# Scaling of w_gate and w_up pieces moved from GpSimd to ScalarE in the first half's steps

### What does this kernel compute?

```python
def layer(x):                                     # cut to what matters
    xn = rmsnorm(x, norm_mix)
    u, gate, q, k, v = project_in(xn, w_in)       # 1024 -> 5 x 512
    uc = causal_depthwise_conv(u, prev, conv_w, conv_b)        # width 4
    r = sigmoid(block_diag(uc, lru_w_a) + lru_b_a)
    i = sigmoid(block_diag(uc, lru_w_x) + lru_b_x)
    a = exp(-8 * r * softplus(-lam))
    h = scan(h * a + sqrt(1 - a * a) * (i * uc))  # over 8192 positions
    y_lru = h * gelu(gate)
    y_att = dilated_attention(q, k, v)            # windows 128, 512, 2048
    x = x + merge_groups(y_lru, y_att, g_lru, g_attn, w_out)
    xn = rmsnorm(x, norm_ffn)
    return x + (silu(xn @ w_gate) * (xn @ w_up)) @ w_down      # 1024 x 2816
```

### Which lines change?

ScalarE multiplies the 48 pieces of `w_gate` and `w_up` by the gain, two of them behind the decay of each of the four groups in steps 2 to 7. GpSimd still issues their loads and stores, now behind a semaphore of ScalarE (`act_w`), and still scales the pieces of `w_in` and `w_out` itself. Order and number of the transfers are the same.

```diff
+        def act_piece(act, i):
+
+            if not NP1 <= i < NP2:
+                return
+            w, kc, t = PIECES[i]
+            cn = 768 if t == 2 else 1024
+            act.wait_ge(*cvf_in[i % 3].at(i))
+            if i >= NP1 + 2:
+                act.wait_ge(*cvb_out[i % 2].at(i - 2))
+            act.activation(out=cv_b[i % 2][:, 0:cn], in_=cv_f[i % 3][:, 0:cn], func=AF.Copy, scale=g_ffn[:, kc:kc + 1]).then_inc(*act_w.on(i))
+
         def act_halo(act, n):
...
             act_tanh(act, n, 0)
             act_decay(act, n, 0)
+            act_piece(act, 8 * n + 0)
+            act_piece(act, 8 * n + 1)
             act_sq_x(act, n + 1, 2)
             act_ucb(act, n, 1)
             out_of(("k", 2), ("k", 3))
             act_tanh(act, n, 1)
             act_decay(act, n, 1)
+            act_piece(act, 8 * n + 2)
+            act_piece(act, 8 * n + 3)
             out_of(("v", 0))
             act_sq_x(act, n + 1, 3)
             act_ucb(act, n, 2)
             act_tanh(act, n, 2)
             out_of(("v", 1))
             act_decay(act, n, 2)
+            act_piece(act, 8 * n + 4)
+            act_piece(act, 8 * n + 5)
             act_ucb(act, n, 3)
             out_of(("v", 2))
             act_tanh(act, n, 3)
             out_of(("v", 3))
             act_decay(act, n, 3)
+            act_piece(act, 8 * n + 6)
+            act_piece(act, 8 * n + 7)
             act.preload_act_table_set("sqrt_and_others")
             for c in range(4):
                 act_root(act, n, c)
...
@@ pool_load
-                if i >= NP1 + 3:
+                if i >= NP2 + 3:
                     pool.wait_ge(*pool_w.at(i - 3))
+                elif i >= NP1 + 3:
+                    pool.wait_ge(*act_w.at(i - 3))
...
@@ pool_piece
-                pool.wait_ge(*cvf_in[i % 3].at(i))
-                if i >= NP1 + 2:
-                    pool.wait_ge(*cvb_out[b].at(i - 2))
-                pool.tensor_scalar(out=cv_b[b][:, 0:cn], in0=cv_f[i % 3][:, 0:cn], scalar1=g_ffn[:, kc:kc + 1], scalar2=1.0, op0=ALU.mult, op1=ALU.mult).then_inc(*pool_w.on(i))
-                pool.wait_ge(*pool_w.at(i))
+                pool.wait_ge(*act_w.at(i))
                 pool.dma_start(out=(wg_s if p[0] == "g" else wu_s)[8 * t:8 * t + cn // 128, :, kc, :].rearrange("f p n -> p f n"),
                                in_=cv_b[b][:, 0:cn].rearrange("p (f n) -> p f n", n=128)).then_inc(*cvb_out[b].on(i))
             pool_load(pool, i + 3)
```

More of the change, by code:

```diff
@@ L336, in emit @@
         lru_out, conv_out = sig("lru_out", 16), sig("conv_out", 16)
-        dve_setup, act_setup, pool_w = sig("dve_setup"), sig("act_setup"), sig("pool_w")
+        dve_setup, act_setup, pool_w, act_w = sig("dve_setup"), sig("act_setup"), sig("pool_w"), sig("act_w")
         act_ssq, pool_rstd, dve_norm, pe_xT = sig("act_ssq"), sig("pool_rstd"), sig("dve_norm"), sig("pe_xT")
```

### What did one profiled run look like?

One profiled execution on the slowest core, in us unless ns is written; L12 is line 12 of the kernel. 1 busy time (PEld: TensorE's weight loads), 2 busy tenths in 40 slices (PEclk: granted clock), 3 DMA queues, 4 the chain that ended last, 5 costly groups with the idle time before them and its releaser, 6 DMA issues.

```text
span 2417.1 us, 39323 instructions; the slowest of 8 cores (2405.0 to 2417.1 us)
## 1 busy us (share of the span) xinstructions
PE 1925.1 (80%) x12526; PEld 958.3 (40%) x12734; DVE 1189.7 (49%) x1823; ACT 996.0 (41%) x1486; POOL 500.3 (21%) x731
## 2 busy tenths in 40 slices
PE   0445677569978998998899899989988998598744
PEld 0212233344444444444444444444444444344422
DVE  1778877545355434545553554445444535522121
ACT  2665665442534345353424434452534244232120
POOL 3546654420011000101110111012011101301210
PEclk9757888759999999999999999999999999898766
DMA  6556785394624652563365247425634652565536
GB/s 142 173 157 189 213 290 171 97 131 157 181 73 145 188 148 70 188 187 87 126 201 170 62 145 232 125 84 180 208 92 118 198 149 62 175 198 171 170 111 215
DMA packets 173296, 373.18 MB, mean 154 GB/s; under 512 B 29382, under 2 KB 35398, under 8 KB 173098
## 3 DMA queue, kind: packets, MB, share of 16 engines
q1 hardware_dynamic: 142666, 282.96, 38.9%
q0 software_dynamic: 30432, 87.71, 12.7%
HBM read 324.79 MB, written 57.32 MB: 158 GB/s over the span
## 4 chain that ended last, share of the span: by engine, by line
PE 63%; DVE 14%; ACT 8%; issue 8%; DMA 3%; SPq 2%; POOL 1%; DVEq 0%; ACTq 0%; POOLq 0%
PE psum L825 25%; PE psum L852 12%; PE psum L654 8%; PE psum L766 4%; PE psum L646 4%; ACT mem_g L1237 3%; DVE mem_w L1360 3%; PE psum L729 3%; DVE mem_w L1390 2%; PE psum L704 2%; DVE mem_g L1559 2%; DVE mem_g L1444 1%; PE psum L907 1%; PE psum L725 1%; DMA mem_r<-wu_s 1%
## 5 line engine op out<-in xcount | busy, mean ns | idle before, releaser
L825 PE MATMUL psum<-mem_g,mem_r 128*128 128x512 bf16 (+1 forms) x3104 | 627.4, 356 | 25.1 <-DMA mem_r<-wu_s 10.8
L825 PEld LDWEIGHTS psum<-mem_g,mem_r 128*128 128x128 bf16 x3168 | 286.8, 99 | 349.8 <-issue 24.6
L1237 ACT ACTIVATE mem_g<-psum 128x1024 bf16<-128x1024 f32 x224 | 229.2, 1023 | 353.6 <-PE psum L704 211.8
L852 PE MATMUL psum<-mem_r,mem_g 128*128 128x512 bf16 (+1 forms) x1365 | 350.1, 396 | 20.5 <-DVE xnT L1301 9.3
L1531 DVE TENSOR_TENSOR mem_g<-mem_q,psum 128x512 bf16<-128x512 f32 (+1 forms) x198 | 123.9, 629 | 429.0 <-PE psum L825 341.8
L1196 ACT ACTIVATE mem_q<-psum 128x512 f32<-128x512 f32 (+1 forms) x198 | 108.3, 551 | 356.9 <-PE psum L825 333.1
L654 PE MATMUL psum<-xnT,mem_r 128*128 128x512 bf16 (+1 forms) x995 | 205.6, 355 | 13.3 <-DVE mem_q L1314 10.8
L852 PEld LDWEIGHTS psum<-mem_r,mem_g 128*128 128x128 bf16 (+1 forms) x1452 | 138.1, 101 | 160.0 <-issue 43.5
L729 PE MATMUL psum<-mem_g,mem_kv 128*128 128x128 bf16 x1280 | 107.7, 232 | 70.6 <-DVE mem_g L1559 48.6
L1559 DVE TENSOR_TENSOR mem_g<-mem_g,mxa 128x1024 bf16<-128x1024 bf16 x128 | 98.8, 777 | 119.2 <-ACT mem_g L1237 119.1
L654 PE MATMUL psum<-xnT,mem_g 128*128 128x512 bf16 x500 | 130.7, 422 | 24.2 <-DVE xnT L1301 9.8
(11 more groups left out here) (193 smaller groups left out, 2704.9 us busy)
## 6 DMA issues: line engine op xcount, KB each, us to landing
mem_r<-wg_s SPq DMA_DIRECT2D x198, 256.0 KB, 4.0
mem_r<-wu_s SPq DMA_DIRECT2D x198, 256.0 KB, 3.9
mem_r<-wd_s SPq DMA_DIRECT2D x198, 256.0 KB, 2.7
mem_r<-wi_s SPq DMA_DIRECT2D x160, 256.0 KB, 3.4
mem_o<-xs SPq DMA_DIRECT2D x40, 512.0 KB, 5.6
mem_g<-xs SPq DMA_DIRECT2D x32, 512.0 KB, 5.3
o_y<-mem_g SPq DMA_DIRECT2D x32, 512.0 KB, 3.3
mem_x<-xs SPq DMA_DIRECT2D x24, 512.0 KB, 4.2
```

Of the source, the lines that this page charges most:

```text
L825: m = pe.matmul(bank(b0 + (w == "u"))[:, 0:NT], lhsT=ring[:, slot_of(n, k), kc, :], rhs=xn2T[:, kc, 0:NT], start=(kc == 0), stop=(kc == 7))
L852: m = pe.matmul(bank(Q(n) + blk)[0:bs, :], lhsT=hmid[:, f, blk * bs:(blk + 1) * bs], rhs=wd[:, (f % 2) * 512:(f % 2 + 1) * 512], start=(f ...
L1237: act.activation(out=E[g % 3], in_=bank(P(n), 2), func=AF.Exp, scale=0.125).then_inc(*act_att.on(m, "exp", g))
```

### What were the times without the change?

| what | value |
| --- | --- |
| time, median of 3 runs | 2414.19 us (2413.78 to 2415.79) |
| profiled execution, its own time | 2418.6 us |
| its span on the slowest core (core 2) | 2417.1 us |
| busy TensorE / VectorE / ScalarE / GpSimd | 1925.1 / 1189.7 / 996.0 / 500.3 us |
| stretch 261.5 to 304.4 us: TensorE / VectorE / ScalarE / GpSimd | 27.99 / 35.37 / 28.44 / 28.26 us |
| granted TensorE clock there | 0.88 |

### Faster or slower?

The kernel now needs 1.3% more time.

The changed kernel takes 2445.9 us (median of four runs, 2443.49 to 2450.38) against 2414.99 us of the kernel before timed beside it: ratio 1.0129, 95% interval 1.0112 to 1.0147. It is 31 us slower. Some executions of every kernel ran longer, with the cores of one die at a lower granted clock; all times and ratios here are of the others.

What follows compares the result with a forecast made beforehand. The prediction took the first half's chain to run mostly over VectorE, with ScalarE becoming the limit after the change. Passes +5 us, about 4 back for narrow pieces, waits +7, sum +8: 2422 us, between 2402 and 2438.

Steps and rivals of the forecast that it cites:

- +1 and +7: Six steps: ScalarE's passes +5 us with about 4 back for 768-column pieces; waits for loads and stores +7; sum +8.
- VectorE is held up while GpSimd scales: First half's steps: conv taps overlapping GpSimd's scalings lose 2.7 us a step, up to 7.8, most of it on the path.
- ScalarE becomes the limit: Each step: eight pieces add 8.4 us, using up 7.5 us of conv waits; 43.8 us a step, 0.9 longer.
- The passes cost +5 us over six steps, less 4 for the narrow pieces: ScalarE, six steps: 1.045 us per 1024-column pass gives +5 us; the last sixteen pieces, 768 columns, give about 4 back.
- The waits for loads and stores: ScalarE's program: in-order waits for loads and for stores two pieces back, a bit over 1 us a step, +7 us.
- The pair ahead of the roots delays the scans: Pair after each step's last decay stands directly ahead of the roots, for which the scans wait; 2.1 us a step.
- The way to the other side: Six steps: transfers always in time, VectorE stays limit; 17 us less, 2397 us; faster by over 0.2% given 0.27.

### Why was the prediction wrong: direction right, the waits sized at a third?

The time lies above the range, 2445.9 us where 2402 to 2438 was given, on the side that was forecast. **The main cause of the net loss is that the waits for the transfers of the pieces, by the trace their stores, moved from GpSimd's program, where they cost nothing measurable, into ScalarE's, which now sets the length of the steps.** With four and five buffers in place of three and two, all work kept, the changed kernel's waits for the pieces are gone and its ratio to the kernel before falls from 1.0129 (1.0112 to 1.0147) to 1.0017 (1.0005 to 1.0030), that is 0.0112 x 2415 = 27 of 31 us; the six steps in which the pieces are scaled fall from 291.9 to 269.6 us. The same deeper buffers in the kernel before, where GpSimd waits, change nothing measurable: ratio 1.0000 (0.9979 to 1.0021).

That is the account of the net loss. The passes themselves cost more than the waits, but they are paid for by what VectorE gains: with GpSimd's scalings cut to 16 columns and nothing put on ScalarE the six steps took 227.6 us, 33.1 less than before; with the full passes on ScalarE and no waits 269.6. The passes spend the whole gain and 8.9 us more, and the waits, counted last, add 22.3: 31.2 us in all, where the prediction had +1 and +7.

Point by point:

- *VectorE is held up while GpSimd scales, and most of that is on the path, 2.7 to 7.8 us a step.* Right. With GpSimd's scalings cut to 16 columns and nothing put on ScalarE, the six steps fell from 260.7 to 227.6 us, 5.5 a step. The Trainium skill, page "SBUF — State Buffer", section "SBUF: two separate sides", says that VectorE and GpSimd share one pair of ports, that one of them gets it for a whole instruction while the other waits, and that ScalarE never waits for it. The traces agree: a tap that overlapped a GpSimd scaling took 1.74 us instead of 0.76, and with the scaling on ScalarE the taps of the same steps have a median of 752 ns, as fast as undisturbed ones.
- *ScalarE becomes the limit, since eight pieces use up its waits for the conv.* Right: those waits went from 42.6 to 0.0 us in the six steps, and VectorE now waits 47.1 us for the gates and 22.8 us for the roots. VectorE's saving of 36.4 us was spent in waiting for ScalarE.
- *The passes cost +5 us over six steps, less 4 for the narrow pieces.* Too small. Without the waits for transfers, the changed kernel's steps are 8.9 us longer than those before (5.7 in the median of the eight cores). A pass over 1024 columns took 1.13 us, not the 1.045 of the square from which it was taken, and ScalarE's idle time without the conv waits was 55.3 / 6 = 9.2 us a step, not 7.0: the prediction spread the conv waits of a longer stretch over seven steps and took the rest from a single step.
- *The waits for loads and stores add "a bit over 1 us" a step, +7 us.* This is the step that failed. They were 17.3 us, 2.9 a step, and taking them away gave back 22.3 us of the steps. The estimate gave one store of 12.29 us as its ground and did not use the sum that stood in the rows: on GpSimd the same waits were 18.0 us, and they came into ScalarE's program at almost that length. What such a wait costs depends on whose program it stands in: with 16-column pieces scaled by GpSimd, 30.7 us of these waits stood in GpSimd's program while the steps were the shortest measured.
- *The pair ahead of the roots delays the scans.* In part: put behind the roots, the ratio falls from 1.0129 to 1.0091, about 9 us, a third of what the deeper buffers gave. But the pieces then also waited less for their stores (8.0 us instead of 16.1, medians of the eight cores), and how much of the 9 us is the place itself is not shown.

The way to the other side, 17 us faster, needed transfers that always land in time and a VectorE that stays the limit; neither was so.

Passes and waits hide each other, so neither can be read off by itself. With pieces of 16 columns on ScalarE the six steps still took 273.2 us, 12.5 more than before, since ScalarE came sooner and waited 39.6 us instead of 17.3. With deeper buffers alone they took 269.6; with both 240.1. The gains are 18.7 and 22.3 us one at a time and 51.8 together. The loop behind it shows in the trace of the kernel with 16-column pieces on ScalarE: pieces at 286.47 us, the second store issued by GpSimd at 289.37, its buffer free at 296.64, while ScalarE was ready 4.33 us earlier.

The worst step, 271.1 to 327.2 us of the kernel after (56 us, where the others were 45 to 49), is the one in which 20 stores of the input projection's weights leave as well, issued from 308 to 326 us; a piece's store held the chain there for 10.92 us. That the crowd is why it took so long is likely from the rates (279 GB/s from 304 to 348 us, 182 from 217 to 261), but no run took those stores away. The kernel before met the same crowd (its store of 12.29 us is from there), and its step took 44.0 us.

What stays open: the 16-column pieces leave most of the scaled weights zero, so the whole times of those kernels (one run each) also contain an FFN on other data; I rest on their six steps, which lie ahead of the FFN. And the deeper buffers lengthened both the loads' lead and the stores'; the trace names stores as the last to arrive ahead of every piece that waited in the changed kernel, though the chain also runs through a load (5.88 us), and the two were not tried apart.

### What carries over to other kernels?

Before work moves to another engine, list the waits that move with it. Here a pass with two output buffers carried the landing time of a store into the program it joined: on GpSimd, which had time to spare, 18 us of waits cost nothing measurable; on ScalarE, which set the step, 17.3 us cost 22.3, and shorter passes waited longer (39.6 us). Either leave the wait behind (more buffers, until the trace shows 0.0 ahead of the pass) or leave the pass where it is; here the first brought the kernel back to where it had been, and no further. And relief of one engine is worth its size only until the next engine's chain takes over: 36 us saved on VectorE here bought nothing, as ScalarE had just been filled.

### What did the runs show of the hardware that was not expected?

- A store of 256 KB issued by GpSimd of the kernel after landed 5.3 to 5.6 us after its issue in the median, and one held the chain for 10.92 us. The Trainium skill, page "DMA: Bandwidth & Descriptors", section "Anatomy of one DMA — SWDGE (gpsimd) path", gives a fit by which 256 KB would take about 2.6 us (2.0 and 262144 / 436000, an estimate from that page); in this kernel, with 197 GB/s moved in the mean of the six steps, the trace shows twice that, and the trace decides. Whether the other traffic is the reason was not tried.
- TensorE stood still for ScalarE as well. Between the roots and the first copies of the next step the projection's matmuls wait until ScalarE has emptied their PSUM: 25.1 us in the six steps (13.0 and 12.1) where it was 3.1 before (0.9 and 2.2). In the rows below TensorE does nothing for three us and more, and the granted clock is then 0.50, that is 1.2 GHz, for the next step's first matmuls; first the kernel after, then the same place of the kernel before:

```profile
274.00:277.00 3.00, 0.00 (x0) 0.00 (x0) 1.44 (x2) 2.97 (x4) 0.00 (x0) 0.86 0.00 0
277.00:280.00 3.00, 0.94 (x3) 0.41 (x4) 0.87 (x2) 2.40 (x6) 1.71 (x5) 0.50 0.01 3
280.00:283.00 3.00, 3.00 (x9) 1.04 (x8) 2.78 (x5) 0.22 (x1) 2.98 (x4) 0.50 0.38 87
283.00:286.00 3.00, 3.00 (x16) 1.32 (x15) 2.51 (x5) 1.50 (x3) 0.00 (x0) 1.00 0.61 160
```

```profile
262.00:265.00 3.00, 2.35 (x6) 0.87 (x7) 1.52 (x3) 2.99 (x5) 0.00 (x0) 0.55 0.96 381
265.00:268.00 3.00, 2.75 (x11) 0.98 (x9) 1.00 (x2) 2.97 (x5) 0.00 (x0) 0.88 0.11 40
268.00:271.00 3.00, 1.44 (x7) 0.71 (x8) 1.36 (x2) 1.91 (x4) 2.44 (x5) 1.00 0.00 0
```

  The columns are those of the busy times by stretch. The clock falls in the kernel before too (0.55), but is back at 1.00 when the next step's first copies start, and over the six steps the mean clock is nearly the same (0.77 before, 0.76 after); so a part of the loss that is due to the clock is not shown. ScalarE in turn waited 26.8 us for these matmuls in the six steps (15.0 and 11.8), where it had waited 17.5 before (10.3 and 7.2): waits that no engine's busy time shows.
